# Decoder layer on 8 cores: pairing two of a chunk's four diagonal slots in the latent attention, and spreading them between full slots

**Profile.** The page is one execution under the profiler, slowest core; times in us unless marked ns, Lnnn a source line. Parts: engine busy times, 40 slices in busy tenths (PEclk is TensorE's granted clock), DMA queues, the critical chain, the costliest instruction groups (busy, mean ns, idle before and its releaser), DMA issues.

```text
span 1716.1 us, 27009 instructions; the slowest of 8 cores (1704.6 to 1716.1 us)
## 1 busy us (share of the span) xinstructions
PE 1573.5 (92%) x7943; PEld 699.2 (41%) x8096; DVE 950.0 (55%) x1262; ACT 1442.3 (84%) x1792; POOL 238.9 (14%) x195
## 2 busy tenths in 40 slices
PE   3899999999988999998899999899999979999994
PEld 1334444444434444443344443344444444444442
DVE  6877888988876432225443312643322477555546
ACT  3588787888768999997899999799999968999992
POOL 2034444544670000000000000000000000000000
PEclk8999999999998999999999999999999989999997
DMA  7943324422236111121221202221121104333223
GB/s 186 227 147 118 115 98 142 139 100 96 70 88 171 37 56 50 44 68 31 67 70 56 68 25 68 62 57 50 56 68 56 38 13 136 117 111 115 107 110 137
DMA packets 41947, 153.05 MB, mean 89 GB/s; under 512 B 5584, under 2 KB 6224, under 8 KB 39376
## 3 DMA queue, kind: packets, MB, share of 16 engines
q1 hardware_dynamic: 40800, 143.85, 25.8%
q0 software_dynamic: 1008, 7.47, 2.5%
HBM read 105.82 MB, written 52.95 MB: 93 GB/s over the span
## 4 chain that ended last, share of the span: by engine, by line
PE 77%; DVE 9%; ACT 6%; issue 4%; DMA 2%; POOL 0%; DVEq 0%; SPq 0%; ACTq 0%; POOLq 0%
PE psx L970 26%; PE psx L993 24%; PE psx L839 13%; PE psx L953 5%; ACT pt L1114 5%; PE psx L862 2%; PE psx L893 2%; PE psx L852 1%; DVE rc L1366 1%; PE psx L903 1%; PE psx L882 1%; DMA xt<-xt 1%; PE psx L942 1%; DVE hx L1167 1%; DVE kt L1304 1%
## 5 line engine op out<-in xcount | busy, mean ns | idle before, releaser
L1114 ACT ACTIVATE pt<-psx 128x1024 bf16<-128x1024 f32 (+3 forms) x1152 | 1054.5, 951 | 105.0 <-PE psx L970 76.5
L970 PE MATMUL psx<-qr,kt 128*128 128x512 bf16 (+3 forms) x2252 | 649.5, 362 | 37.8 <-ACT pt L1114 27.1
L993 PE MATMUL psx<-pt,vp 128*128 128x512 bf16 (+3 forms) x2262 | 637.1, 362 | 3.3 <-issue 0.2
L970 PEld LDWEIGHTS psx<-qr,kt 128*128 128x128 bf16 x2304 | 198.1, 97 | 342.2 <-issue 244.4
L993 PEld LDWEIGHTS psx<-pt,vp 128*128 128x128 bf16 x2304 | 222.2, 98 | 226.3 <-issue 3.0
L1320 DVE TENSOR_TENSOR rr<-psx,xo 128x512 f32<-128x512 f32 x128 | 88.0, 690 | 286.0 <-PE psx L953 283.8
L1460 POOL TENSOR_TENSOR ps<-px,eb 128x512 bf16<-128x512 f32 x128 | 176.8, 1400 | 165.6 <-ACT px L1083 134.7
L953 PE MATMUL psx<-wo,g 128*128 128x512 bf16 x496 | 185.9, 384 | 11.1 <-DVE g L1346 5.7
L1308 DVE CAST vp<-psx 128x512 bf16<-128x512 f32 x62 | 42.8, 691 | 150.8 <-PE psx L942 150.2
L839 PE MATMUL psx<-ho,w3g 128*128 128x512 bf16 x492 | 117.8, 381 | 1.1
L1366 DVE RECIPROCAL rc<-rc 128x256 f32<-128x256 f32 x64 | 111.9, 1749 | 2.4
(11 more groups left out here) (124 smaller groups left out, 1413.8 us busy)
## 6 DMA issues: line engine op xcount, KB each, us to landing
xt<-xt SPq DMA_DIRECT2D x15, 2048.0 KB, 9.5
xo<-x_own SPq DMA_DIRECT2D x32, 512.0 KB, 4.4
r_spill<-rr SPq DMA_DIRECT2D x32, 512.0 KB, 2.9
xo<-r_spill SPq DMA_DIRECT2D x32, 512.0 KB, 3.7
out<-ob SPq DMA_DIRECT2D x32, 512.0 KB, 2.8
q_spill<-qst SPq DMA_DIRECT2D x32, 256.0 KB, 3.5
g_spill<-sg SPq DMA_DIRECT2D x16, 512.0 KB, 4.4
qr<-q_spill SPq DMA_DIRECT2D x32, 256.0 KB, 3.9
```

The costliest lines, as they stand in the source:

```text
L970: m = e.matmul(PSX[k % 2][:, t * 512:t * 512 + 512 - c0], lhsT=KT[hh][:, kb * 128:(kb + 1) * 128], rhs=QR[m_ % 4][:, hh, c0:512], start=Tr ...
L993: m = e.matmul(acc[:, c0:512], lhsT=VP[:, kb, hh:hh + 2, :], rhs=PT[k % 3][:, t, 0:512 - c0], start=(s == 0 and n == 0), stop=(s == 4 * j ...
L1114: e.activation(out=PT[k % 3][:, :, 0:w], in_=PSX[k % 2][:].rearrange("p (a b) -> p a b", a=2)[:, :, 0:w], func=AF.Exp).then_inc(s_exp, 1)
```

**Old kernel.**

| | before |
|---|---|
| median of 3 runs | 1719.18 us (1717.41 to 1723.66) |
| profiled execution, span of the slowest core | 1716.1 us (cores 1704.6 to 1716.1) |
| TensorE (PE) busy | 1573.5 us, 92% |
| ScalarE (ACT) busy | 1442.3 us, 84% |
| VectorE (DVE) busy | 950.0 us, 55% |
| exps of the slots, L1114 | x1152, 1054.5 us busy, 105.0 us idle ahead of them, 76.5 of it until L970 |
| score matmuls, L970 | 649.5 us busy, 37.8 us idle ahead |
| value matmuls, L993 | 637.1 us busy, 3.3 us idle ahead |

**Reference program.**

```python
def block_attn(args):
    i, qn, qp = args
    s = (jnp.einsum('bqhd,bkhd->bhqk', qn, k_nope)
         + jnp.einsum('bqhr,bkr->bhqk', qp, k_pe)).astype(jnp.float32) * scale
    q_idx = i * BLOCK + jnp.arange(BLOCK)
    mask = key_idx[None, :] <= q_idx[:, None]
    s = jnp.where(mask[None, None], s, -jnp.inf)
    p = jax.nn.softmax(s, axis=-1).astype(v.dtype)
    return jnp.einsum('bhqk,bkhd->bqhd', p, v)
...
y = jnp.concatenate([o_a, o_b], axis=-1) * jax.nn.silu(gate)
x = x + y @ w_out[layer]
```

**Patch.** The diagonal slots g = 1 and g = 3 of a head's chunk become one slot: 384 and 128 queries side by side, 512 in each half. The three diagonal slots that are left are dealt out between the full slots, one after each of the first full ones; for j = 0 there are three slots and no full one. The list falls from 1152 to 1088 slots, and the same fillers are placed over it. The exp waits first for the value matmuls of three slots ago, then for its scores; before it was the other way round.

```diff
-        slots = [(p, j, hh, s) for p in range(4) for j in range(NSL) for hh in range(2) for s in range(4 * j + 4)]
+        def chunk_kinds(j):
+            diag = [("d", (2,)), ("d", (0,)), ("d", (1, 3))] if j else [("d", (0,)), ("d", (2,)), ("d", (1, 3))]
+            full = [("f", s) for s in range(4 * j)]
+            out = []
+            for s in range(max(len(full), 3)):
+                out += full[s:s + 1] + diag[s:s + 1]
+            return out
+        def last_slot(j):
+            return 4 * j + 2
+        kinds = [chunk_kinds(j) for j in range(NSL)]
+        slots = [(p, j, hh, s) for p in range(4) for j in range(NSL) for hh in range(2) for s in range(4 * j + 3)]
...
+        def slot_pieces(k):
             p, j, hh, s = slots[k]
-            if s < 4 * j:
-                return [(2 * s, 0), (2 * s + 1, 0)], False
-            g = s - 4 * j
-            return [(8 * j + g, 128 * g), (8 * j + 4 + g, 128 * g)], True
+            kind, what = kinds[j][s]
+            if kind == "f":
+                return [((2 * what, 2 * what + 1), 0, 0)], False
+            at, out = 0, []
+            for g in what:
+                out.append(((8 * j + g, 8 * j + 4 + g), 128 * g, at))
+                at += 512 - 128 * g
+            return out, True
...
-                        k = first + (2 * n + 1) * 8 * c // 8
+                        k = first + (2 * n + 1) * (8 * c - 4) // 8
...
-                for t, (kb, c0) in enumerate(blocks):
-                    wait_built(q, p, kb)
-                    m = e.matmul(PSX[k % 2][:, t * 512:t * 512 + 512 - c0], lhsT=KT[hh][:, kb * 128:(kb + 1) * 128], rhs=QR[m_ % 4][:, hh, c0:512],
-                                 start=True, stop=not (diag and t == 0))
-                    if diag and t == 0:
-                        m = e.matmul(PSX[k % 2][:, 0:128], lhsT=IDN[:], rhs=NEGT[:], start=False, stop=True)
+                pieces, diag = slot_pieces(k)
+                for t in range(2):
+                    for kbs, c0, at in pieces:
+                        kb, o = kbs[t], t * 512 + at
+                        wait_built(q, p, kb)
+                        m = e.matmul(PSX[k % 2][:, o:o + 512 - c0], lhsT=KT[hh][:, kb * 128:(kb + 1) * 128], rhs=QR[m_ % 4][:, hh, c0:512],
+                                     start=True, stop=not (diag and t == 0))
+                        if diag and t == 0:
+                            m = e.matmul(PSX[k % 2][:, o:o + 128], lhsT=IDN[:], rhs=NEGT[:], start=False, stop=True)
...
-                for n, t in enumerate((1, 0)):
-                    kb, c0 = blocks[t]
-                    q.wait_ge(s_exp, k + 1)
-                    m = e.matmul(acc[:, c0:512], lhsT=VP[:, kb, hh:hh + 2, :], rhs=PT[k % 3][:, t, 0:512 - c0], start=(s == 0 and n == 0),
-                                 stop=(s == 4 * j + 3 and n == 1))
+                q.wait_ge(s_exp, k + 1)
+                todo = [(kbs[t], c0, at, t) for t in (1, 0) for kbs, c0, at in pieces]
+                for n, (kb, c0, at, t) in enumerate(todo):
+                    m = e.matmul(acc[:, c0:512], lhsT=VP[:, kb, hh:hh + 2, :], rhs=PT[k % 3][:, t, at:at + 512 - c0], start=(s == 0 and n == 0),
+                                 stop=(s == last_slot(j) and n == len(todo) - 1))
...
-                w = 512 - blocks[0][1]
-                q.wait_ge(s_qk, k + 1)
+                w = slot_width(k)
                 if k >= 3:
                     q.wait_ge(s_pv, k - 2)
+                q.wait_ge(s_qk, k + 1)
```

More of the change, by code:

```diff
@@ L570, in freed, with slot_width @@
             return where[en][1] + 1
-        slots = [(p, j, hh, s) for p in range(4) for j in range(NSL) for hh in range(2) for s in range(4 * j + 4)]
+        def chunk_kinds(j):
[9 more added lines that the diff above has]
+        slots = [(p, j, hh, s) for p in range(4) for j in range(NSL) for hh in range(2) for s in range(4 * j + 3)]
         sidx = {sl: k for k, sl in enumerate(slots)}
         NS = len(slots)
-        def slot_blocks(k):
+        def slot_pieces(k):
             p, j, hh, s = slots[k]
-            if s < 4 * j:
-                return [(2 * s, 0), (2 * s + 1, 0)], False
-            g = s - 4 * j
-            return [(8 * j + g, 128 * g), (8 * j + 4 + g, 128 * g)], True
+            kind, what = kinds[j][s]
[6 more added lines that the diff above has]
+            return out, True
+        def slot_width(k):
+            return sum(512 - c0 for _, c0, _ in slot_pieces(k)[0])
         fill = {k: [] for k in range(-1, NS + 1)}
@@ L614, in build @@
             for n in range(32):
-                cur = max(cur, sidx[(3, j, 1, 4 * j + 3)] + 7.0)
+                cur = max(cur, sidx[(3, j, 1, last_slot(j))] + 7.0)
                 k = int(cur)
@@ L787, in sync_prog @@
                 pm, jm = (m - 4) // NSL, (m - 4) % NSL
-                events.append((sidx[(pm, jm, 1, 4 * jm + 3)], 0, "q", m))
+                events.append((sidx[(pm, jm, 1, last_slot(jm))], 0, "q", m))
             halves = [("os", b) for b in range(NOB)] + [("op", b) for b in range(NOB)]
@@ L802, in sync_prog @@
                     pm, jm = (n - 4) // NSL, (n - 4) % NSL
-                    q.wait_ge(s_qk, sidx[(pm, jm, 1, 4 * jm + 3)] + 1)
+                    q.wait_ge(s_qk, sidx[(pm, jm, 1, last_slot(jm))] + 1)
                     e.dma_start(out=QR[n % 4][:], in_=q_dram[jn, :, 2 * pn:2 * pn + 2, :]).then_inc(s_ql[n % 4], 16)
@@ L966, in scores @@
                 q.wait_ge(s_krl[0 if j == 0 else 1 if j < 5 else 2], 64)
-                blocks, diag = slot_blocks(k)
-                for t, (kb, c0) in enumerate(blocks):
-                    wait_built(q, p, kb)
-                    m = e.matmul(PSX[k % 2][:, t * 512:t * 512 + 512 - c0], lhsT=KT[hh][:, kb * 128:(kb + 1) * 128], rhs=QR[m_ % 4][:, hh, c0:512],
-                                 start=True, stop=not (diag and t == 0))
-                    if diag and t == 0:
-                        m = e.matmul(PSX[k % 2][:, 0:128], lhsT=IDN[:], rhs=NEGT[:], start=False, stop=True)
+                pieces, diag = slot_pieces(k)
[7 more added lines that the diff above has]
+                            m = e.matmul(PSX[k % 2][:, o:o + 128], lhsT=IDN[:], rhs=NEGT[:], start=False, stop=True)
                 m.then_inc(s_qk, 1)
@@ L1371, in dve_prog @@
                 p, j, hh, s = slots[k]
-                if k == 16:
+                if k == sidx[(0, 1, 0, 0)]:
                     wait_q_stored(q, 4 * NSL)
@@ L1375, in dve_prog @@
                     gate_y(gy_at[k], slice(0, 4) if gy_at[k] < NSL - 1 else slice(0, 3), 0, 512)
-                if s == 4 * j + 3:
+                if s == last_slot(j):
                     read_acc(k)
@@ L1382, in dve_prog @@
                 for n in range(2):
-                    if k >= n + 1 and slots[k - n - 1][2] == 1 and slots[k - n - 1][3] == 4 * slots[k - n - 1][1] + 3:
+                    if k >= n + 1 and slots[k - n - 1][2] == 1 and slots[k - n - 1][3] == last_slot(slots[k - n - 1][1]):
                         norm_half(NSL * slots[k - n - 1][0] + slots[k - n - 1][1], n)
```

**Predicted.** The prediction took ScalarE's exps to set the pace, TensorE close behind. Its sum was 1719.2 - 10.8 - 1 - 20 - 1 + 5 = 1691, rounded up to 1692 us, range 1677 to 1709 in 8 of 10 cases.

**After the run.** Run time went down by 1.8%.

The kernel after takes 1687.97 us (median of 4 runs, 1687.6 to 1692.5) against 1719.26 us before: a ratio of 0.982, 95% interval 0.9805 to 0.9839, 31.3 us less. The profiled execution's slowest core spans 1686.1 us (cores 1679.2 to 1686.1). In some executions of every kernel one die shows a lower granted clock and a longer time; times and ratios here are of the other executions.

A forecast was written before the change was run, and what follows sets the result against it.

The forecast's parts named there:

- What bounds the stretch: Where the change acts, ScalarE's exps set the pace at 1059.5 us plus 104.9 us idle, with TensorE close behind.
- The swapped waits: At the exp's two waits, the new order saves about 1 us, as the scores come last.
- The pairing: On ScalarE, one 1024-wide exp replaces a 768- and a 256-wide one, 64 times: 10.8 us, plus about 1 us of gaps.
- Another 22 us of idle time behind the 256-wide exps: On ScalarE, 64 x 0.35 us behind these exps; with 12.3 us ahead, of the 34 us about 20 gained.
- The last head pair: Where output pieces lie thickest, the gain runs into TensorE, whose columns don't fall; 5 us taken off the gain.
- The strongest way to be slower: TensorE sets the pace, packed fillers wait for VectorE, first slots on accumulators: about 1732 us; chance of slower by over 0.5%: 0.05.

**Why the prediction was right, and where it was wrong.**

The time forecast was 1692 us, in a range from 1677 to 1709; 1688.0 us was measured. The sum came out by luck: two of its terms were wrong by 15 and 14 us, in opposite directions. The measured cause is double. The order of the exp's two waits gives about half: with the swap alone the old kernel takes 1704.4 us, ratio 0.9914, and the stretch in which the exps of the slots run goes from 1163.7 to 1147.8 us. The pairing of diagonal slots gives nearly all of the other half: 12.9 us more, to 1134.9 us, with the diagonal slots left together behind the full ones. Spreading them gives the last 1.1 us, to 1133.8 us, hardly more than two equivalent kernels differ (0.7 us). The stretch is counted from the first exp's start to the last one's, median of the 8 cores.

**What bounds the stretch, ScalarE with TensorE close behind: right, as far as it goes.** The swap touches ScalarE's waits alone and took 15.9 us off the stretch. But where TensorE was late nothing changed: a quarter of the exps start 1075 to 1084 ns after the full one ahead, in the old kernel and with the waits swapped, and ScalarE stands idle ahead of them. The forecast's 1059.5 us of exps with 104.9 us of idle time, as the whole stretch of 1165 us, was misread a little: 1059.5 counts the overlap of two exps of different shape twice, the exps together ran for 1054.5 us, and the rest is other work of ScalarE.

**"The swapped waits I take to be worth about 1 us": this step failed.** They were worth 15.9 us on the old slots and 13.8 us on the new ones. The reasoning was that the scores come last anyway, so that the order can't matter. But it matters just because they come last: whatever stands behind the last wait is done late. In the traces each wait is an instruction of its own on ScalarE, 55 ns from the next. In a fifth of the exps the wait for the scores is passed 875 ns after the start of the full exp ahead; with the other wait behind it the exp starts at 992 ns, and with the waits swapped at 937 ns. For a third the scores come early enough that the exp starts at 921 ns in either order. So the share that starts after 990 to 1022 ns fell from 21% to 3%, and the share under 940 ns rose from 34% to 55%. With the wait for the value matmuls taken out of the old kernel altogether the ratio was 0.9908, the same as with the swap; taken out of the new kernel it changed nothing (1687.5 against 1688.0 us). So the cost is that of a second wait behind the one that ends late. The sign was in the trace of the kernel before: 945.5 us of busy time for 960 exps of 1022 ns means that exps overlap, by 37 ns on average, and something set how far. The Trainium skill, in "ScalarE: Activation LUTs", section "What ACT_TABLE_LOAD costs", says that back-to-back ACTIVATEs overlap by about 93 ns. The trace shows 101 ns (1022 - 921) where neither wait held the next exp up, 85 ns where the scores' wait did, and 30 ns where the second wait stood behind it.

**The pairing, 10.8 us of ScalarE's own time and about 1 us of gaps: nearly right in size.** The whole effect of pairing was 12.9 us: the time in which exps ran fell by 7.9 us (1042.8 to 1034.9) and idle time by 4.9 us (101.2 to 96.3). The durations of all exps, added up, fell by just the 10.8 us, from 1095.7 to 1084.9 us; but of them 52.9 us ran beside another exp before the pairing and 50.1 us after it, so 2.8 us came back. It brought 4.2, 6.8 and 2.0 us in head pairs 0 to 2 and nothing in pair 3.

**Another 22 us of idle time behind the 256-wide exps, of which with the 12.3 us ahead of them 20 would be gained: this step failed.** The idle time behind the 256-wide exps was larger than that, 36.7 us in the kernel before (the estimate took 0.37 us from one place). But it wasn't there to be gained. With the waits swapped in both, pairing took the idle time behind short exps from 51.9 to 26.7 us, and that behind exps of full width rose from 47.6 to 67.0 us. ScalarE stood idle for 101.2 us before the pairing, 96.3 us with it and 95.5 us with the slots spread as well: 5.7 us and not 20. TensorE's own idle time in the stretch was 44 us before the pairing and 35 us with it, so it had little to give; that this is why the idle time came back elsewhere fits, and isn't shown. The forecast also took a 597 ns exp as nearly enough to cover a full slot's scores. It isn't: from the end of a full exp to the start of the full exp two slots on there are 0.83 us (0.14 us to the start of its scores, 0.59 us of matmuls, 0.10 us to the exp), and the short exp between overlaps that end by only 0.10 us. Between full slots a short exp therefore leaves 0.34 us of idle time behind it at 512 wide and 0.56 at 256. In the kernel after ScalarE stands idle for 28.1 us behind the 64 512-wide exps, which are the short ones left. Short slots side by side have shorter scores to wait for: 0.71 us where it is 0.83 between full ones. That is why spreading four single slots made the stretch 21.3 us longer than leaving them together (1147.8 to 1169.1 us), and the kernel as a whole slower than before, ratio 1.0044. With the pair there is one short exp left for each head's chunk, and it makes little difference where it stands (26.7 us of idle time behind it at the chunk's end, 28.1 us between full slots).

**The last head pair takes little of the gain, 5 us taken off: right in size.** It went from 301.4 to 299.4 us, all of it by the swap; the other three lost 9.3, 11.5 and 7.2 us. The reason given, that TensorE is full there, fits: after the pair's first 60 us it was busy for 237.4 of 242 us before the change and for 235.2 of 239 us after it. No run took the output pieces out of that pair.

**The strongest way to be slower** was TensorE setting the pace, with fillers packed more tightly that wait for VectorE. TensorE did go from 38.85 to 39.92 busy us in the 40 from 1200 us on, and its waits for VectorE in the stretch from 21.3 to 25.0 us, 2.0 of them for the accumulators; it didn't make the kernel slower. No sum stood behind the 1732 us of this case.

**What to carry to other kernels.**

Where an instruction has two waits, put the one that ends last at the end of the list, and leave out one that the other implies; here that was worth as much as the rebuilt slot list. In a two-deep pipeline of unequal steps, reckon for each short step what the step behind it needs from release to ready (here 0.83 us), and join short steps before spreading them. Idle time beside a short step isn't sure to be gained by taking the step away, as it can come back elsewhere: of 20 us forecast so, 5.7 came. Change one thing at a time in a study, since a right total can rest on two wrong terms.

**What the runs showed of the hardware that wasn't expected.**

- An exp of 1022 ns on ScalarE can start 921 ns after the one ahead, so 101 ns of it are hidden. It starts 937 ns after it where the scores' wait is passed at 875 ns, and 992 ns after it where a second, long-met wait stands behind that one, which is a fifth of the cases.
- Each wait is a record of its own on ScalarE, 55 ns from the next, and the exp starts 62 ns after a wait that ends late. A second wait that had long been met, standing ahead of the late one, cost nothing: 1687.5 us without it, 1688.0 us with it.
- The profile puts most of this loss into no wait: with the swap the idle time until L970 ahead of full exps stayed at 63.8 us, and it was the busy sum, at the same mean of 1022 ns, that fell from 945.5 to 934.3 us.
